# Row-tile values, chunk-by-chunk release, a turned gather and a moved table in a three-stage fp32 model kernel

## The diff under test

- The second half of the value columns is finished by row tile: row tile 0's last twelve products, then row tile 1's. ScalarE copies row tile 0 out under row tile 1's products. The values that need row tile 0 alone come next; the transposes of the first heads stand between the values of unit 11 and unit 13.
- ScalarE and VectorE take the first outputs' squares and sums before the half `HALF_DOUT + 1`.
- Turned rows are released by chunk of 128 features, not by pair.
- Expert 0's rows are gathered turned: `xn` is the stationary side and `pick` the moving one, 32 products of 128 columns in place of 8 of 512 columns and 8 transposes; the high part lands in banks 2 and 3, the low part in 0 and 1, and the copy through `xg` is gone.
- The overflow table is built two groups into expert 7.
- Four spare products stand between the mLSTM transposes and the output projection.
- Ahead of the router, ScalarE squares the second half before it evacuates it, and rounds `HALF_MOE + 2` after the rows; VectorE takes the mean before its part of the evacuation.

```diff
             def xt_wait(n):
-                return lambda hh: pe.wait_ge(xt_ready, 4 * n + 2 * hh + 2)
+                return lambda hh: pe.wait_ge(xt_ready, KC * n + 4 * hh + 4)
+
+            def chunk_wait(n, k):
+                return lambda: pe.wait_ge(xt_ready, KC * n + k + 1)
...
             def second_part():
-                pe.wait_ge(xt_ready, 2)
+                pe.wait_ge(xt_ready, 3)
                 pe.wait_ge(lo_ready, 1)
             columns_by_tokens(HALF_Q, [4, 5, 6, 7],
-                              inserts={0: first_part, 2: second_part, 4: lambda: pe.wait_ge(xt_ready, 3),
-                                       6: lambda: pe.wait_ge(xt_ready, 4)})
+                              inserts={k: chunk_wait(0, k) for k in range(KC)} | {0: first_part, 2: second_part})
...
             transpose_xs(1, 0, (0,))
+            keep_busy(4, 7)
             def second_heads():
-                pe.wait_ge(xt_ready, 4 + 2)
+                pe.wait_ge(xt_ready, KC + 3)
                 transpose_xs(1, 0, (1,))
-            tokens_by_columns(HALF_MOUT, 0, [7, 0], inserts={0: lambda: pe.wait_ge(xt_ready, 4 + 1), 2: second_heads,
-                                                             4: lambda: pe.wait_ge(xt_ready, 4 + 4)})
+            tokens_by_columns(HALF_MOUT, 0, [7, 0],
+                              inserts={k: chunk_wait(1, k) for k in range(KC)} | {2: second_heads})
...
-            tokens_by_columns(HALF_DVV + 2, 0, V_BANKS[1], bank_free=v2_bank_free,
-                              inserts={1: several((unit, 13), (early_values, 0)), 2: lambda: unit(14),
-                                       3: several((unit, 15), (early_values, 2)), 5: lambda: turn_a(14),
-                                       7: lambda: sums_turned(15)})
+            def last_values():
+                steps = {1: several((unit, 13), (early_values, 0)), 2: lambda: unit(14),
+                         3: several((unit, 15), (early_values, 2))}
+                wh, wl = half(HALF_DVV + 2, 0, 4)
+                for k in range(4):
+                    if k in steps:
+                        steps[k]()
+                    for t, b in enumerate(V_BANKS[1]):
+                        if k == 0:
+                            v2_bank_free(t)
+                        mm = three(ps[:, b, :], xt_hi[:, k, t * P:(t + 1) * P], xt_lo[:, k, t * P:(t + 1) * P],
+                                   wh[:, k, :], wl[:, k, :], k == 0, False)
+                mm.then_inc(half_used, 1)
+                wh, wl = half(HALF_DVV + 3, 0, 4)
+                for t, b in enumerate(V_BANKS[1]):
+                    for k in range(4):
+                        if (t, k) == (0, 2):
+                            turn_a(14)
+                        if (t, k) == (1, 0):
+                            sums_turned(15)
+                        mm = three(ps[:, b, :], xt_hi[:, 4 + k, t * P:(t + 1) * P], xt_lo[:, 4 + k, t * P:(t + 1) * P],
+                                   wh[:, k, :], wl[:, k, :], False, k == 3)
+                    mm.then_inc(half_used if t else v_first, 1)
+
+            last_values()
+            pe.wait_ge(dv_ready, 3)
+            for i in (8, 10, 12, 14):
+                values(i)
+            pe.wait_ge(dv_ready, 4)
+            values(9)
+            values(11)
             transpose_xs(4, 1, (0,))
-            pe.wait_ge(dv_ready, 4)
-            for i in range(DH, 2 * DH):
-                values(i)
+            values(13)
+            values(15)
...
-            xt_wait(4)(0)
             pe.wait_ge(max_ready, 2 * DH)
-            dout(0, 0)
+            dout(0, 0, {k: chunk_wait(4, k) for k in range(4)})
...
             transpose_x(5, 1, 12)
-            for i in (2, 3):
-                pe.wait_ge(xt_ready, 4 * 5 + i + 1)
-                mm = narrow(1, 0, NE, ps[0:NE, 4, 0:T], (2 * i, 2 * i + 1))
+            for k in range(KC // 2, KC):
+                chunk_wait(5, k)()
+                mm = narrow(1, 0, NE, ps[0:NE, 4, 0:T], (k,))
             mm.then_inc(router_done, 1)
...
-                for nh in range(2):
-                    for i, (xn, t) in enumerate([(xn, t) for xn in (xn_hi, xn_lo) for t in range(NT)]):
-                        if xn is xn_lo and nh == 0:
-                            pe.wait_ge(xn_ready, t + 1)
-                        mm = pe.matmul(ps[:, 2 + nh, :], pick[:, t, :], xn[:, t, nh * NW:(nh + 1) * NW],
-                                       start=(i == 0), stop=(i == 3))
-                    mm.then_inc(gather_done, 1)
-
-            def turn_gathered(n, c=None):
-
-                if c is None:
-                    pe.wait_ge(xg_landed, 16 * n)
                 for b in range(2):
-                    if c is not None:
-                        pe.wait_ge(xg_ready[b], c + 1)
+                    for bank, xn in ((2 + b, xn_hi), (b, xn_lo)):
+                        for k in range(4):
+                            f0 = (4 * b + k) * P
+                            for t in range(NT):
+                                if xn is xn_lo and b == 0 and k == 0:
+                                    pe.wait_ge(xn_ready, t + 1)
+                                mm = pe.matmul(ps[:, bank, k * P:(k + 1) * P], xn[:, t, f0:f0 + P], pick[:, t, :],
+                                               start=(t == 0), stop=(t == NT - 1))
+                        mm.then_inc(xg_turned if xn is xn_hi else gather_done, 1)
+
+            def turn_gathered(n):
+
+                pe.wait_ge(xg_landed, 16 * n)
+                for b in range(2):
                     for k in range(4):
...
             gather(0)
-            turn_gathered(0, 0)
             first_gate(0, HALF_MOE, 0)
...
                         w = scale if scale is not None else col[:, c0 + c:c0 + c + 1]
-                        ins = act.activation(xt_hi[:, c, :], ps[:, T_BANKS[n][i], j * T:(j + 1) * T], ACT.Copy, scale=w)
-                    ins.then_inc(t_hi, 1)
+                        act.activation(xt_hi[:, c, :], ps[:, T_BANKS[n][i], j * T:(j + 1) * T], ACT.Copy, scale=w)\
+                           .then_inc(t_hi, 1)
...
-            def copy_v(n):
-                act.wait_ge(half_used, HALF_DVV + 2 * n + 2)
-                for t, b in enumerate(V_BANKS[n]):
-                    act.activation(vv[:, t, n * NW:(n + 1) * NW], ps[:, b, :], ACT.Copy,
-                                   scale=small[:, S_RSTD + t:S_RSTD + t + 1]).then_inc(dv_ready, 1)
+            def copy_v(n, t):
+                act.activation(vv[:, t, n * NW:(n + 1) * NW], ps[:, V_BANKS[n][t], :], ACT.Copy,
+                               scale=small[:, S_RSTD + t:S_RSTD + t + 1]).then_inc(dv_ready, 1)
...
                 if s == 12:
-                    copy_v(0)
+                    act.wait_ge(half_used, HALF_DVV + 2)
+                    copy_v(0, 0)
+                    copy_v(0, 1)
                 hi(HALF_DQ + s)
                 for i in steps:
                     unit(i)
             act.preload_act_table(ACT.Sqrt)
+            square_outputs(0)
             hi(HALF_DOUT + 1)
-            square_outputs(0)
             evac_a(2 * DH - 2)
             act.wait_ge(tot_done, 1)
             act.activation(oms[:, 4, :], ps[:, 1, 0:2 * DH], ACT.Square, scale=SUB_EPS ** 0.5).then_inc(tot_squared, 1)
             evac_a(2 * DH - 1)
+            act.wait_ge(v_first, 1)
+            copy_v(1, 0)
             root_outputs(0)
-            copy_v(1)
+            act.wait_ge(half_used, HALF_DVV + 4)
+            copy_v(1, 1)
             evac_xt(4, None, (0, 1), scale=sub_w[:, 0:1])
             hi(HALF_DOUT + 2)
             square_outputs(1)
             evac_xt(5, C_ENORM, (0, 1))
-            hi(HALF_MOE + 2)
+            act.wait_ge(x_added, 12)
+            squares(1)
             evac_xt(5, C_ENORM, (2, 3))
-            squares(1)
             root(4)
             act.wait_ge(recip_ready, 3)
             act.wait_ge(xs_ready, 2 * 2 + 4)
             for t in range(NT):
                 act.activation(xn_hi[:, t, :], xs[:, t, :], ACT.Copy, scale=small[:, S_RSTD + t:S_RSTD + t + 1])\
                    .then_inc(xn_h, 1)
+            hi(HALF_MOE + 2)
             act.preload_act_table(ACT.Exp)
             act.wait_ge(gap_ready, 1)
             act.activation(gsc[:, :, 1:2], gsc[:, :, 0:1], ACT.Exp).then_inc(gexp_ready, 1)
-
-            def gathered_rows(n):
-                act.wait_ge(gather_done, n * 2 + 1)
-                act.activation(xg[:, 0:NW], ps[:, 2, :], ACT.Copy).then_inc(xg_ready[0], 1)
...
-            gathered_rows(0)
             gathered(0)
...
-                    dve.wait_ge(t_hi, 4 * n + i + 1)
+                    dve.wait_ge(t_hi, KC * n + 2 * i + 2)
                     for j in range(2):
                         c = 2 * i + j
                         w = scale if scale is not None else col[:, c0 + c:c0 + c + 1]
-                        ins = dve.scalar_tensor_tensor(out=xt_lo[:, c, :], in0=ps[:, T_BANKS[n][i], j * T:(j + 1) * T],
```

(61 more changed lines are left out.)

## The computation

```python
v = proj[..., 2 * DIFF_QK_WIDTH:].reshape(B, S, DIFF_HEADS, DIFF_V_DIM).transpose(0, 2, 1, 3)
a = p[:, :, 0] - lam * p[:, :, 1]
o = einsum('bhqk,bhkv->bhqv', a, v)            # values
o = rms_norm(o, subln, SUBLN_EPS) * (1.0 - lam_init)
x = x + o.transpose(...).reshape(B, S, -1) @ w_out
...
logits = (xt @ w_router) + b_router
top_logit, top_expert = lax.top_k(logits, TOP_K)
gates = jax.nn.softmax(top_logit, axis=-1)
xs = xt[slot_token]                            # rows of one expert together
ys = swiglu(xs, w_gate[e], w_up[e], w_down[e])
out = zeros.at[slot_token].add(ys * slot_gate)
```

## The kernel as it stood

| | before |
|---|---|
| device time, median of 3 (lowest to highest) | 1467.32 us (1465.53 to 1467.41) |
| profiled execution: its time / span in the trace | 1468.88 us / 1467.1 us |
| TensorE busy | 1441.6 us (98%) |
| VectorE busy | 1146.4 us (78%) |
| ScalarE busy | 966.5 us (66%) |
| mean granted TensorE clock | 0.996 |
| granted clock, 88 to 105 us / 430 to 462 us | 0.90 / 0.95 |
| TensorE busy in 88 to 105 us, 430 to 462 us, 480 to 498 us | 14.73, 29.22, 16.05 us |
| start to start of 512-column products at clock 1.00 | 0.23 us |
| one expert in the steady part | 119.2 us |
| DMA in the steady part | 376 to 384 GB/s |

### One profiled run, no edit

The page is one execution under the profiler, slowest core; times in us unless marked ns, Lnnn a source line. Parts: engine busy times, 40 slices in busy tenths (PEclk is TensorE's granted clock), DMA queues, the critical chain, the costliest instruction groups (busy, mean ns, idle before and its releaser), DMA issues.

```text
span 1467.1 us, 19148 instructions
## 1 busy us (share of the span) xinstructions
PE 1441.6 (98%) x6882; PEld 1196.4 (82%) x6882; DVE 1146.4 (78%) x949; ACT 966.5 (66%) x836; POOL 62.6 (4%) x79
## 2 busy tenths in 40 slices
PE   8999999999999999999999999999999999999997
PEld 8878888888987788888888888888888888887885
DVE  6755554545776788888888888888888888889997
ACT  4665343444565677777777777777777777777775
POOL 3020000000000410000000000000000000001100
PEclk9999999999999999999999999999999999999999
DMA  9448655554534599999999999999999999998992
GB/s 337 153 151 317 201 199 173 199 182 163 179 137 160 178 400 394 393 396 383 373 386 371 385 372 379 374 377 389 379 358 396 368 377 389 376 376 301 397 384 116
DMA packets 190070, 451.75 MB, mean 308 GB/s; under 512 B 7573, under 2 KB 7653, under 8 KB 189776
## 3 DMA queue, kind: packets, MB, share of 16 engines
q1 hardware_dynamic: 184816, 431.52, 80.5%
q0 software_dynamic: 4912, 19.20, 3.5%
q10 hardware_dynamic: 304, 0.53, 0.1%
HBM read 440.17 MB, written 11.04 MB: 308 GB/s over the span
## 4 chain that ended last, share of the span: by engine, by line
PE 92%; DVE 3%; DMA 2%; ACT 2%; issue 1%; SPq 0%; ACTq 0%; DVEq 0%
PE ps L640 29%; PE ps L642 29%; PE ps L641 29%; PE ps L781 2%; DMA raw<-in_mlstm_w_in 1%; DVE w_lo L1528 1%; ACT w_hi L1161 1%; DMA raw<-in_moe_w_down 1%; PE ps L929 1%; PE ps L699 1%; PE ps L1080 0%; DVE xt_lo L1549 0%; PE ps L948 0%; PE ps L649 0%; ACT xt_hi L1181 0%
## 5 line engine op out<-in xcount | busy, mean ns | idle before, releaser
L1528 DVE TENSOR_TENSOR w_lo<-raw,w_hi 128x2048 fp32r<-128x2048 f32 x406 | 925.2, 2291 | 211.3 <-ACT w_hi L1161 210.3
L1161 ACT ACTIVATE w_hi<-raw 128x2048 fp32r<-128x2048 f32 x406 | 778.3, 1918 | 253.8 <-PE ps L642 246.7
L640 PE MATMUL ps<-w_hi,xt_hi 128*128 128x512 f32 x1296 | 514.4, 397 | 3.7 <-DVE w_lo L1528 1.6
L642 PE MATMUL ps<-w_hi,xt_lo 128*128 128x512 f32 x1296 | 506.0, 390 | 0.0
L641 PE MATMUL ps<-w_lo,xt_hi 128*128 128x512 f32 x1296 | 505.5, 390 | 0.0
L640 PEld LDWEIGHTS ps<-w_hi,xt_hi 128*128 128x128 f32 x1296 | 243.8, 188 | 57.8 <-DVE w_lo L1528 4.4
L642 PEld LDWEIGHTS ps<-w_hi,xt_lo 128*128 128x128 f32 x1296 | 243.7, 188 | 52.0
L641 PEld LDWEIGHTS ps<-w_lo,xt_hi 128*128 128x128 f32 x1296 | 243.9, 188 | 48.0
L640 PE MATMUL ps<-w_hi,hid_t_hi 128*128 128x512 f32 x544 | 214.3, 394 | 0.8
L642 PE MATMUL ps<-w_hi,hid_t_lo 128*128 128x512 f32 x544 | 212.2, 390 | 0.0
L641 PE MATMUL ps<-w_lo,hid_t_hi 128*128 128x512 f32 x544 | 211.8, 389 | 0.0
(11 more groups left out here) (300 smaller groups left out, 669.5 us busy)
## 6 DMA issues: line engine op xcount, KB each, us to landing
raw<-in_moe_w_down SPq DMA_DIRECT2D x112, 1024.0 KB, 7.4
raw<-in_moe_w_up SPq DMA_DIRECT2D x111, 1024.0 KB, 7.5
raw<-in_moe_w_gate SPq DMA_DIRECT2D x110, 1024.0 KB, 7.5
raw<-in_ffn_w_gate SPq DMA_DIRECT2D x14, 1024.0 KB, 5.1
raw<-in_ffn_w_up SPq DMA_DIRECT2D x14, 1024.0 KB, 5.2
raw<-in_ffn_w_down SPq DMA_DIRECT2D x14, 1024.0 KB, 4.9
raw<-in_diff_w_in SPq DMA_DIRECT2D x12, 1024.0 KB, 5.2
raw<-in_mlstm_w_in SPq DMA_DIRECT2D x11, 1024.0 KB, 12.8
```

Of the source, the lines that this page charges most:

```text
L640: pe.matmul(out_ap, s_hi, m_hi, start=start, stop=False)
L642: return pe.matmul(out_ap, s_lo, m_hi, start=False, stop=stop)
L1161: act.activation(w_hi[:, s % SPLIT_SLOTS, :], src, ACT.Copy).then_inc(hi_ready, 1)
L1528: dve.tensor_tensor(w_lo[:, ring, :], src, w_hi[:, ring, :].bitcast(F32), ALU.subtract)\
```

## Measured

About level: a run takes 0.18% less time than it did.

The changed kernel takes 1464.8 us in the median of 12 executions (1463.1 to 1466.99); beside it the kernel before takes 1467.37 us (12 executions, 1464.87 to 1469.76). The ratio is 0.9982, with a 95% interval of 0.9974 to 0.9989: 2.6 us less, faster beyond the noise, but by less than 0.2%. The forecast was 1461.3 us, 6.0 us less.

What follows compares the result with a forecast made beforehand. TensorE, busy for 98% of the span, was taken to bound the kernel. Savings of 1.5 + 3.1 + 0.4 + 1.5 = 6.5 us, less 0.5 for later weight halves, gave 1461.3 us, range 1458.3 to 1464.5.

Steps and rivals of the forecast that it cites:

- Mixer outputs: Before the mixer's output projection: spare products fill TensorE's 1.56 us idle time and hold the clock, saving 1.5 us.
- Last values: Last value products to attention's output projection: new order fills the 1.92 us wait, 7.1 us becomes about 4, saving 3.1.
- Router: Router ahead of the gather: moves little, since the squares now delay the split; no saving counted.
- Gather of expert 0's rows: Gather to expert 0's first product, 4.1 us: 32 products at 0.11 us take 3.5 us, saving 0.4 us.
- rival price of 0.21 us a product: Gather in the slower case: each 128-column product takes 0.21 us, gather costs 3 us more; chance of slower kernel 0.04.
- Overflow table: Start of expert 7: TensorE's 1.6 us wait goes, VectorE having spare time two groups later; saves 1.5 us.
- Transfers: Memory transfers follow the released buffers, so gains should add; 0.5 us taken off for weight halves that come later.

## Review

### Why the prediction was wrong

The direction was right, the size was not: 6.0 us forecast, 2.6 measured, and the measured 1464.8 us lies just above the range (1458.3 to 1464.5).

**Main cause: half of the forecast gain, 3.2 of 6.0 us, was time at the lower clock that the one traced execution had and the average one has only in part.** The clock's two levels are 2.4 and 1.2 GHz (granted clock 1.00 and 0.5). In the trace of before it sat at the lower one for a stretch behind the 1.56 us wait at the mixer's output and again behind the 1.92 us wait at the last values, each worth 1.6 us. The prediction summed both as certain costs. They are not: with the last values (the last products of attention weights and value columns) put back as they were, and the same 1.92 us wait, the trace showed granted clock 1.00, and the kernel was only 0.48 us longer up to the output projection than the changed kernel; 1465.16 us in the median against 1464.80. Without the four spare products ahead of the mixer's output projection the clock held as well and the kernel took 1464.5 us, no more than with them. At equal clock the two parts together are worth 0.5 us up to attention's output projection (362.54 us before, less 3.23 at the low clock, against 358.79), not 4.6. The executions show the same: of 33 further ones of before, 10 had a mean clock of 0.996 and averaged 1469.3 us, 15 had 0.997 and 1467.3, 7 had 0.998 and 1466.7, and one had 0.999 and 1465.4. In the eight traces a mean clock of 0.998 goes with no low-clock stretch, 0.997 with one, 0.996 and 0.995 with two. Read by that, an estimate, before has 1.1 such stretches on average, and the changed kernel, with 0.997 in six of its 12 executions and 0.998 or 0.999 in six, has 0.5. The mean clock does not say behind which wait they lay. This is also why the two traces differ by 4.1 us and the medians by 2.6: the trace of before is an execution of 1468.88 us, 1.5 above its median.

The Trainium skill, "TensorE: Matmul & The Clock Gate", section "What's actually happening", says that the gate's watching is not tied to the kernel's start, so that the same kernel meets it differently from one execution to the next. These traces agree: 1.92 us of idle time with and without a fall, 1.97 us with and without, 1.62 without and 1.64 with. Of the ten waits of 1.56 to 1.97 us in the eight traces, seven were followed by a low-clock stretch and three were not.

**Mixer outputs, forecast 1.5 us.** The forecast let four spare products fill the wait and hold the clock, with the projection 0.3 us later. The traces gave 1.64: the projection came 0.2 us earlier, and from its first product to the next transposes it took 2.96 us at full clock instead of 4.41. But the median shows nothing for the spare products (1464.5 us without them). They cost 0.35 us, about what releasing the turned rows by chunk brings (0.39 us), and without them the clock held in the one trace taken.

**Last values, forecast 3.1 us.** The work behind the last column product was put at 4 us, and it took 4.1 (452.70 to 456.78). But the term was mis-sized twice; the traces gave 2.2 us, and 0.5 at equal clock. The low clock was counted in (1.6 us), and a new wait was missed: moving ScalarE's squares ahead of a weight half of 1.92 us left its copy of unit 14 (the attention of one head over the first 128 tokens) behind that half, while the new order needs the copy sooner. TensorE waited 0.87 us; with the copy ahead of the half the wait was gone and the way from the mixer's transposes to attention's output projection was 1.1 us shorter.

**Router, forecast as little moved.** This step failed outright: it lost 1.6 us, 0.5 of it idle time and 1.1 the clock (in the kernel without spare products, with the same wait and the clock held, the stretch took 8.47 us, against 9.56 here and 7.96 before). The squares that ScalarE now takes ahead of copying the turned rows out of PSUM (the evacuation) were blamed in advance for a small delay; they cost nothing (7.94 us with the mean alone put back, 7.96 with the squares put back too). The mean did it. VectorE's sum of 128x2 lasted 1.21 us until GpSimd's products ended, 0.15 us when placed later, and held the evacuation: TensorE idled 1.97 us instead of 1.40, and in the trace the clock fell. With that one line back behind the evacuation the stretch was as long as before the change (7.94 us against 7.96), and the kernel took 1463.57 us, 0.9974 of before. The Trainium skill, "SBUF — State Buffer", section "SBUF: two separate sides", says that VectorE and GpSimd share one pair of SBUF ports, that an instruction of VectorE with two SBUF inputs and one of GpSimd that reads SBUF exclude each other, and that the later one waits for the whole of the other. The trace agrees: this sum has two SBUF inputs, GpSimd's products read `x` and `moe_w`, and the sum ended with GpSimd's instruction (484.61 and 484.59); the evacuation, with one input in PSUM, was not held.

**Gather of expert 0's rows, forecast 0.4 us.** It gave 0.43 us, and the price was right: of the 32 products of 128 columns all but the first eight (0.13) started every 0.11 us at full clock, as the transposes did. The forecast's own sum was not: 4.1 us less 3.5 is 0.6, and the stretch from the first product to expert 0's first took 3.71 us (4.14 before), not 3.5. That the two slips cancel is luck. The rival price of 0.21 us a product did not come.

**Overflow table, forecast 1.5 us.** Building it two groups later brought 1.79 us at the start of expert 7, and took 0.75 back, 0.53 of it as one wait on the half behind the table: 1.04 us. The forecast gave VectorE spare time two groups into the expert, and it had less. With the table put in front again the kernel took 1466.64 us, so by the medians the move is worth about 1.6 us, an uncertain figure, as the intervals of the two kernels overlap: its 1.6 us wait was also one behind which the clock sometimes falls. At equal clock it is the largest single part of what was measured.

**Transfers, taken off 0.5 us.** In the trace of the changed kernel nothing was lost to them, and expert 0 gained 0.52 us. That gain is luck: it is one wait for the transfer of a weight half, which five of the eight traces have, in kernels with and without the change's parts, and three have not. With the mean alone put back, expert 0 took 0.45 us longer than in the changed kernel by this wait.

At equal clock the traces leave about 2.1 us: 4.2 less the 3.2 that before lost at the low clock plus the 1.1 that the changed kernel lost in the router; without the 0.5 us of that transfer it is 1.6. With 0.6 low-clock stretches of 1.1 to 1.6 us avoided on average, as estimated above, that makes 2.3 to 3.1 us, which agrees with the 2.6 us of the medians.

### What to carry to other kernels

A stretch at the lower clock in one trace is not a certain cost: price a wait by its idle time, and the clock behind it by how many executions show it. Before a small VectorE instruction is moved forward, look at what GpSimd does in that moment, since the smallest instruction can hold the one behind it for as long as GpSimd's takes. When a step is moved ahead on an in-order engine, list what its neighbours now stand behind, and who needs them sooner than before.

### What the runs showed of the hardware

- Whether the clock falls behind a wait of 1.6 to 2.0 us differed between executions with the same wait: 1.92 us, granted clock 0.79 over 453 to 461 us in one trace and 1.00 over 452 to 459 in another; 1.97 us at the router, 9.56 us with a fall and 8.47 without. Ten waits of 1.56 to 1.97 us were traced, and a fall followed seven.
- A VectorE sum over 128x2 took 1.21 us beside GpSimd's products over 128x512 and 0.15 us otherwise.
- Products of 128 columns with a rounded fp32 stationary side started 0.11 to 0.13 us apart at clock 1.00, 32 in 3.7 us, where 512 columns take 0.23 us.
- The same 1 MB weight half, 52 us into expert 0, kept ScalarE waiting 0.54 to 0.69 us for its transfer in five traces and not at all in three.
